# Hybrid diffusion trunk on one core: native products for the first sixteen modulation units, and those of the first FFN set singly between gate and up units

## The chip, the cores and the metric

The kernel runs on one core of a Trainium2 chip. The time is device microseconds of one launch. Three runs of the kernel before gave 2284.51, 2288.08 and 2289.41 us; runs are compared by their medians. A core has TensorE (matmul), VectorE, ScalarE, GpSimd (POOL in the profile) and SyncE, which issues most of the loads. Weights come from HBM by DMA.

## The reference

Two layers work on 384 tokens (128 context, 256 latent). Every layer is FFN, token mixer, FFN, each on modulated input and with a gated residual. The modulation is a product of two conditioning vectors with a weight matrix:

```python
mod_ctx = jnp.einsum('d,lde->le', jax.nn.silu(c_ctx), w_mod) + b_mod
mod_lat = jnp.einsum('bd,lde->lbe', jax.nn.silu(c), w_mod) + b_mod[:, None]

def _layer(x, mod, p, states):
    sh1, sc1, g1, sh2, sc2, g2, sh3, sc3, g3 = jnp.split(mod, N_MOD, axis=-1)
    x = _layernorm(ALPHA * x + 0.5 * g1 * _swiglu(_modulate(x, sh1, sc1), p['ffn_w_gu'][0], p['ffn_w_down'][0]),
                   p['ln_g'][0], p['ln_b'][0])
    ...
```

The model width is 1024 and an FFN is 2816 wide. Nothing can start before sh1 and sc1 of layer 0 are there: 2 x 1024 columns of `w_mod` against two vectors. The change is about these columns, and about one block of modulation columns that is computed within the first FFN.

## The kernel before

All weights are streamed in units of 512 KB, 128 partitions x 1024 fp32, through six buffer sets (`raw`, `whi`, `wlo`). SyncE loads a unit into `raw[s]` when the set is free (`w_used`). ScalarE rounds it into `whi[s]` (a cast to fp32r, line 1228, signal `w_hi`), four units ahead of its use (`AHEAD`). POOL computes `wlo = raw - whi` in the place of `raw` (line 683, signal `w_split`). TensorE multiplies in three products per block, hi*hi, hi*lo and lo*hi, 384 columns wide (lines 716 to 718 for single units, 745 to 747 for the first four of an FFN). A gate/up unit (`gu`) has 8 blocks, so 24 matmuls.

Modulation columns come in three ways. Most are row dot products on VectorE. One block of 512 columns per phase is computed on TensorE in four mod units (`mod_product`, line 725): the conditioning vectors are the stationary operand (4 columns, `cond_s`, hi and lo parts), and the weights move past in 512 columns, so that a 4x512 row comes out in a bank. ScalarE copies it to `modrow`, and a turn of four small matmuls (line 732) makes columns of it, with 2 columns each.

The start stage does the same for the sixteen units of sh1 and sc1 (`U_MOD0`). TensorE's loop over them is at the end of its part of `build`; after every four units ScalarE copies a row (line 1257) and TensorE turns it (`first_turn`, line 1182). The low part of these units is shared: columns from 320 on by VectorE (line 1705, signal `low0`), the first 320 (`LOW0`) by POOL. VectorE waits for the last turn (`turned0`), adds the bias (`adaln`, line 1733), ScalarE modulates x (line 1271) and rounds it (line 1275), VectorE makes the low part (line 1753), and the first FFN starts.

The order of units in the first FFN is a list, `sequence(l)["f1"]`. For layer 0 it is gu0 to gu3, four mod units, gu4, the turn, gu5 and on. gu0 to gu3 run side by side over the eight chunks of the modulated input (`first_units`), so all four sets are held until the end of this stage. A gate unit (even number) and the up unit behind it are a pair; ScalarE takes the tanh of the gate (line 1328), and VectorE multiplies (lines 1830, 1833), which frees the two banks (`gated`). The pairs use banks 0 to 3 in turn. ScalarE and VectorE also prepare banks 4 to 7 with the conditioning rows (`conditioned`) for the row dot products.

Of the kernel before, what the change touches and what calls it, by code (L numbers as in the profile page):

```python
# [34 lines left out]
P = 128  # L35
# [8 lines left out]
MIX = 512  # L44
# [70 lines left out]
def sequence(l):  # L115

    first = parts_of("gu", 0, 4)
    gap, rest = mods(0), parts_of("gu", 4, U_GU)
    return {
        "f1": (first + gap if l == 0 else gap[:3] + first + gap[3:]) + rest[:1] + [("turn", 0, 0)] + rest[1:],  # L120
        "hd": mods(1)[:3] + parts_of("gr", 0, 2) + parts_of("hf", 0, 2) + mods(1)[3:]
        + parts_of("hf", 2, 3) + [("turn", 1, 0)] + parts_of("hf", 3, 8) + parts_of("hq", 0, 4)
        + parts_of("hi", 0, 1) + parts_of("hg", 0, 1),
        "hg": parts_of("mv", 0, 1) + parts_of("mo", 0, 1) + parts_of("mq", 0, 4) + parts_of("mk", 0, 4),
        "n0": parts_of("bg", 0, 2),
        "ml": [(n, b, 0) for n, b in (("xbc", 0), ("bg", 2), ("xbc", 1), ("bg", 3), ("xbc", 2), ("bg", 4),
                                      ("xbc", 3), ("bg", 5), ("xbc", 4), ("xbc", 5))],
        "nm": parts_of("mz", 0, 1),
        "si": parts_of("bg", 6, 12),
        "sp": parts_of("bg", 12, 21),  # L130
        "n2": parts_of("bg", 21, 24),
        "f2": mods(2) + [("turn", 2, 0)],
    }
# [18 lines left out]
assert U_SPLIT[0] % NSET == 0 and PER % NSET == 0  # L152

MOD_ORDER = (2, 3, 4, 5, 6, 7, 8, 0, 1)
LOW0 = UW * 5 // 16


PAR, _n = {}, 0
# [21 lines left out]
def build(nc, ins, outs):  # L180
    ctx = ExitStack()
    with ctx:
# [3 lines left out]
        def at(name, shape, offset, dt=F32):  # L186
            size = int(np.prod(shape[1:])) * (1 if dt == U8 else 4)
            return nc.alloc_sbuf_tensor_at(name, shape, dt, offset=offset), offset + (size + 31) // 32 * 32
# [52 lines left out]
            *[(n, [P, T]) for n in ("tb0", "tb1", "sb0", "sb1", "vb0", "vb1", "sq0", "sq1", "std", "rstd",  # L241
                                    "ht0", "ht1")])
        tb, sbf, vb, sq, ht = (tb0, tb1), (sb0, sb1), (vb0, vb1), (sq0, sq1), (ht0, ht1)
        modrows = (modrow, at("modrow_b", [P, MIX], e0 - 2 * 1536 - 2 * 1536 - 2 * 1536)[0])
        made, e9 = region(e0, *[(f"mrow{i}", [P, D]) for i in range(NM)], ("cnd", [P, 2, D]), ("mprod", [P, D]))
        mrow, cnd, mprod = made[:NM], made[NM], made[NM + 1]
        assert e9 <= 229376
# [87 lines left out]
        def sem(name):  # L335
            return ctx.enter_context(nc.semaphore(name))
# [8 lines left out]
        start_loads = sem("start_loads")  # L345
        stored = sem("stored")
        ready = sem("ready")
        rows0_out = sem("rows0_out")
        low0 = sem("low0")
        turned0 = sem("turned0")  # L350
        row_loaded = [sem(f"row_loaded{i}") for i in range(NM)]
        cnd_loaded = sem("cnd_loaded")
        row_used = sem("row_used")
# [236 lines left out]
        def glob(l, k):  # L590

            return k + (l * U_SPLIT[0] + U_MOD0)

        def in_set(k):
            return (U_MOD0 + k) % NSET

        def unit_split(pe, l, k):
            pe.wait_ge(w_split, glob(l, k + 1))

        def unit_done(eng, l, k):  # L600
            eng.wait_ge(w_used, glob(l, k + (1 + NSET)))
# [1 line left out]
        def each_unit(eng, first, count, body):  # L603

            if count >= PER:
                with eng.Fori(0, count // PER) as i:
                    for m in range(PER):
                        body(lambda n: i * (PER // n), first + m)
            for m in range(count // PER * PER, count):
                body(lambda n: 0, first + m)  # L610
# [69 lines left out]
        @block.gpsimd  # L680
        def _(pool):
            def low(s, w):
                nc.gpsimd.tensor_tensor(wlo[s][:, 0:w], raw[s][:, 0:w], whi[s][:, 0:w].bitcast(F32),  # L683
                                        ALU.subtract).then_inc(w_split, 1)

            def mod_unit(i, m):
                pool.wait_ge(low0, i(1) + (m + 1))
                low(m % NSET, LOW0)

            each_unit(pool, 0, U_MOD0, mod_unit)  # L690
            for l in range(L):
                enter(l)
                def unit(i, k):
                    pool.wait_ge(w_hi, glob(l, i(1) + (k + 1)))
                    low(in_set(k), width(l, k))

                for first, count in ((UF1, U_GU + 4), (UD1, U_DOWN), (UM, U_MIX[l]), (my().UF2, U_GU + 4),
                                     (my().UD2, U_DOWN)):
                    each_unit(pool, first, count, unit)
# [3 lines left out]
        def _(pe):  # L703
# [17 lines left out]
            def mod_product(bank, s, m):  # L721

                for c in range(2):
                    for w in (whi, wlo):
                        last = mm(bank[0:4, :], cond_s[:, 2 * m + c, :], w[s][:, c * MIX:(c + 1) * MIX],
                                  start=(m == 0 and c == 0 and w is whi), stop=(m == 3 and c == 1 and w is wlo))
                return last

            def turn(out):

# [445 lines left out]
                                  True).then_inc(w_used, 1)  # L1176


            def first_turn(g):
                pe.wait_ge(rows0_out, g + 1)  # L1180
                for b in range(4):
                    last = mm(ps[7][:, 8 * g + 2 * b:8 * g + 2 * b + 2], modrows[g % 2][0:4, b * P:(b + 1) * P],
                              pick[0:4, :], start=True, stop=True)
                last.then_inc(turned0, 1)

            for m in range(U_MOD0):
                pe.wait_ge(w_split, m + 1)
                mod_product(ps[m // 4 % 2], m % NSET, m % 4).then_inc(w_used, 1)
                if m % 4 == 3 and m > 3:
                    first_turn(m // 4 - 1)  # L1190
            first_turn(U_MOD0 // 4 - 1)
            pe.wait_ge(start_loads, 16 * (7 + L))
            for l in range(L):
                enter(l)
# [26 lines left out]
        def _(act):  # L1221
# [3 lines left out]
            def round_unit(turn_, s, w=UW):  # L1225

                act.wait_ge(raw_loaded[s], (turn_ + 1) * 16)
                act.copy(whi[s][:, 0:w], raw[s][:, 0:w]).then_inc(w_hi, 1)  # L1228
# [18 lines left out]
            act.wait_ge(ready, 4)  # L1247
            af(lb_w[:, 0:2, :], lb_w[:, 0:2, :], ACT.Exp).then_inc(ready, 1)

            for m in range(AHEAD):  # L1250
                round_unit(0, m)

            def first_row(g):
                act.wait_ge(w_used, 4 * g + 4 + NSET)
                if g >= 2:
                    act.wait_ge(turned0, g - 1)
                act.copy(modrows[g % 2][0:4, :], ps[g % 2][0:4, :]).then_inc(rows0_out, 1)

            for m in range(U_MOD0):
                k = m + AHEAD  # L1260
                round_unit(k // NSET, k % NSET)
                if m % 4 == 1 and m > 4:
                    first_row(m // 4 - 1)
            first_row(U_MOD0 // 4 - 1)

            def modulated(j, n, scale, bias):

# [413 lines left out]
        def _(dve):  # L1681
# [17 lines left out]
            dve.wait_ge(start_v, 3)  # L1699
            tt(lb_w[:, 0:2, :], lb_in[:, :, :], lb_w[:, 2:3, :].to_broadcast([P, 2, 8]),  # L1700
               ALU.subtract).then_inc(ready, 1)
            def mod_unit(i, m):
                s = m % NSET
                dve.wait_ge(w_hi, i(1) + (m + 1))
                tt(wlo[s][:, LOW0:UW], raw[s][:, LOW0:UW], whi[s][:, LOW0:UW].bitcast(F32),
                   ALU.subtract).then_inc(low0, 1)

            each_unit(dve, 0, PER, mod_unit)

            dve.wait_ge(start_loads, 16 * (7 + L))  # L1710
            tt(x[:, :, P:T], x[:, :, P:T], pos[:, :, :], ALU.add)
            for par in pars:
# [9 lines left out]
            dve.wait_ge(start_v, 5)  # L1722
            tt(lbs[:, 1, :], lb_w[:, 1, :], lb_w[:, 3, :], ALU.mult).then_inc(start_v, 1)
            dve.wait_ge(start_v, 6)

            for m in range(PER, U_MOD0):
                mod_unit(lambda n: 0, m)

            def adaln(chunks, src, bias, done):

# [14 lines left out]
                ins_.then_inc(start_v, 1)  # L1745
                dve.wait_ge(start_v, marks["n"])

            dve.wait_ge(turned0, U_MOD0 // 4)
            adaln(MOD_ORDER[7:], ps[7][:, 0:2 * U_MOD0].rearrange("p (a b) -> p a b", b=2), bmod0[:, :], start_done)

            def low(j, n):
# [72 lines left out]
            def ffn(l, j, u0):  # L1824
# [17 lines left out]
                if j == 0:  # L1842
                    for f in range(NF):
                        pair_done(lambda n: 0, f, f % 2, my().made["gu", 2 * f + 1][2][0])
                        if f == 3:
                            conditioned(2 * l)
                        row_blocks(l, "f1", f)
                    layer_rows(l)
                    dve.wait_ge(evac, my().first_evac["turn", 0] + 1 + passed(evac))
                    dve.wait_ge(row_used, rows_until(l, "f1"))  # L1850
                    b0 = PAR["bmod"]
                    adaln(MOD_ORDER[:3], modr[:, 0:U_MOD1, :], pars[now["l"]][:, b0:b0 + U_MOD1], finished)
                    down(l, 2 * j)
                    return
# [574 lines left out]
def laid_out(a):  # L2429
# [4 lines left out]
    def units(w, n):  # L2434
        lead = w.shape[:-2]
        K, N = w.shape[-2:]
        w = w.reshape(*lead, K // P, P, N // n, n)
        return np.moveaxis(w, (-2, -3, -4, -1), (-4, -3, -2, -1)).reshape(*lead, N // n, P, K // P * n)
# [6 lines left out]
    def rows_units(m):  # L2445
        n, K, N = m.shape
        return m.reshape(n, 4, 2, P, N // MIX, MIX).transpose(0, 4, 1, 3, 2, 5).reshape(n, N // MIX, 4, P, KC * P)

    wm = rows_units(a["w_mod"]).reshape(L, 9, KC, P, KC * P)
    bm = a["b_mod"].reshape(L, 9, KC, P)  # L2450

# [1 line left out]
        return np.concatenate([m[:, list(MOD_ORDER[:7])], np.roll(m, -1, 0)[:, list(MOD_ORDER[7:])]], 1).reshape(  # L2453
            L, U_MOD, *m.shape[3:])

    r["w_mod"] = f(wm[0, :2].reshape(U_MOD0, P, KC * P))
    r["bmod0"] = f(bm[0, :2].reshape(U_MOD0, P).T)
    wm = streamed(wm)
    gu = units(a["ffn_w_gu"], P)
# [104 lines left out]
```

## Time and profile before

| | before |
|---|---|
| median of 3 runs | 2288.08 us (2284.51 to 2289.41) |
| profiled execution, its time | 2282.55 us |
| its span | 2280.8 us |
| mean granted TensorE clock | 0.981 |
| TensorE busy | 2154.3 us |
| VectorE, ScalarE, POOL busy | 1378.4, 902.7, 1178.3 us |

A row of a timeline has the start in us, the duration in us, the engine, the line of the kernel, the operation, what it writes and reads, and how many like instructions are merged. In square brackets stands the idle time before it and what ended it. PEld is TensorE's weight load. PEclk and the clock of a stretch are the granted clock of TensorE: 1.00 is 2.4 GHz and 0.50 is 1.2 GHz. A row of a stretch has its bounds and length, then busy time and number of instructions of PE, PEld, VectorE, ScalarE and POOL, then the granted clock, the share of the DMA engines and GB/s. In the view of a tile, a row has shortest, median and longest duration in ns and the first and last start in us.

### The profile page before, as it was taken

The page shows a single profiled execution, that of the slowest core. Times are in us where ns is not written, and L with a number is a line of the kernel's source. Part 1 is how long each engine was busy: PE and PEld are TensorE (multiplying, and loading weights), DVE is VectorE, ACT ScalarE, POOL GpSimd, SP SyncE. Part 2 cuts the span into 40 slices and gives each one's busy share as a digit, 9 for nine tenths or more (in the row PEclk, how much of TensorE's full clock was granted, in tenths as well). Part 3 has the DMA queues.
Part 4 walks back from the last instruction along what each step waited for, and adds up shares of the span by engine and source line. Part 5 has one row for each costly group of instructions (what it writes and reads, how often), then busy time and mean ns, then how long its engine had stood idle before and what let it go on. Part 6 is the DMA issues. An engine that isn't in the chain of part 4 may idle for free.

```text
span 2280.8 us, 32352 instructions
## 1 busy us (share of the span) xinstructions
PE 2154.3 (94%) x12346; PEld 2060.3 (90%) x12346; DVE 1378.4 (60%) x2133; ACT 902.7 (40%) x1376; POOL 1178.3 (52%) x500
## 2 busy tenths in 40 slices
PE   4999998999999998999999999899998999999997
PEld 1899998879989998999989999897898899899997
DVE  4488776765565575786147779694747447554422
ACT  4423227332544526332263222644344462533222
POOL 5555556533343555655556555564424346475552
PEclk8899999999999999999999999999999999999998
DMA  7455674422333334665445668543322333344432
GB/s 283 139 196 196 217 243 138 128 76 83 95 94 97 102 120 139 199 198 158 127 139 185 203 200 273 169 134 94 92 85 84 110 93 111 103 151 125 127 119 69
DMA packets 95730, 324.68 MB, mean 142 GB/s; under 512 B 11120, under 2 KB 17392, under 8 KB 95088
## 3 DMA queue, kind: packets, MB, share of 16 engines
q1 hardware_dynamic: 88272, 313.06, 43.2%
q10 hardware_dynamic: 7328, 9.83, 1.3%
q8 instruction: 89, 1.46, 0.3%
q14 instruction: 41, 0.34, 0.0%
HBM read 318.65 MB, written 4.20 MB: 142 GB/s over the span
## 4 chain that ended last, share of the span: by engine, by line
PE 81%; DVE 8%; ACT 5%; issue 3%; POOL 1%; DMA 1%; SPq 0%; DVEq 0%; ACTq 0%; POOLq 0%
PE ps L716 21%; PE ps L718 21%; PE ps L717 21%; PE ps L866 2%; PE ps L867 2%; PE ps L868 2%; PE ps L917 2%; ACT x L1304 1%; ACT whi L1228 1%; PE ps L1152 1%; PE ps L1153 1%; PE ps L1154 1%; POOL wlo L683 1%; PE ps L1129 1%; ACT ht L1271 1%
## 5 line engine op out<-in xcount | busy, mean ns | idle before, releaser
L683 POOL TENSOR_TENSOR wlo<-raw,whi 128x1024 fp32r<-128x1024 f32 (+2 forms) x496 | 1178.0, 2385 | 1064.5 <-ACT whi L1228 1040.8
L1228 ACT CAST whi<-raw 128x1024 fp32r<-128x1024 f32 (+1 forms) x496 | 511.9, 1037 | 844.4 <-DMA raw<-in_w_f 423.9
L716 PE MATMUL ps<-h_hi,whi 128*128 128x384 f32 x2176 | 736.3, 338 | 13.7 <-DVE vb L1833 5.5
L718 PE MATMUL ps<-h_hi,wlo 128*128 128x384 f32 x2176 | 730.1, 336 | 0.0
L717 PE MATMUL ps<-h_lo,whi 128*128 128x384 f32 x2176 | 730.0, 335 | 0.0
L716 PEld LDWEIGHTS ps<-h_hi,whi 128*128 128x128 f32 x2176 | 410.8, 189 | 20.9 <-POOL wlo L683 8.6
L717 PEld LDWEIGHTS ps<-h_lo,whi 128*128 128x128 f32 x2176 | 410.8, 189 | 1.0 <-issue 1.0
L718 PEld LDWEIGHTS ps<-h_hi,wlo 128*128 128x128 f32 x2176 | 410.5, 189 | 0.0
L1812 DVE SCALAR_TENSOR_TENSOR mprod<-mrow,ps 128x1024 f32<-128x1024 f32 x208 | 253.3, 1218 | 7.4
L716 PE MATMUL ps<-act_hi,whi 128*128 128x384 f32 x704 | 235.8, 335 | 3.6 <-DVE vb L1833 3.6
L718 PE MATMUL ps<-act_hi,wlo 128*128 128x384 f32 x704 | 235.2, 334 | 0.0
L717 PE MATMUL ps<-act_lo,whi 128*128 128x384 f32 x704 | 235.2, 334 | 0.0
L1918 DVE SCALAR_TENSOR_TENSOR x<-ps,mod,x 128x128 f32<-128x128 f32 x96 | 35.5, 413 | 206.6 <-PE ps L718 206.4
L1833 DVE SCALAR_TENSOR_TENSOR vb<-sb,ps 128x384 f32<-128x384 f32 x88 | 48.8, 554 | 147.2 <-PE ps L718 145.4
L716 PEld LDWEIGHTS ps<-act_hi,whi 128*128 128x128 f32 x704 | 132.1, 188 | 4.8 <-issue 4.8
L717 PEld LDWEIGHTS ps<-act_lo,whi 128*128 128x128 f32 x704 | 132.2, 188 | 0.0
L718 PEld LDWEIGHTS ps<-act_hi,wlo 128*128 128x128 f32 x704 | 132.1, 188 | 0.0
L1837 DVE CAST act_hi<-vb 128x384 fp32r<-128x384 f32 (+1 forms) x88 | 125.2, 1423 | 5.4 <-DVE vb L1833 3.1
L1839 DVE TENSOR_TENSOR act_lo<-vb,act_hi 128x384 fp32r<-128x384 f32 (+1 forms) x88 | 124.1, 1411 | 4.8
L1830 DVE SCALAR_TENSOR_TENSOR sb<-tb,ps 128x384 f32<-128x384 f32 x88 | 48.5, 551 | 86.8 <-ACT tb L1328 86.8
L866 PE MATMUL ps<-whi,h_hi 128*128 128x512 f32 x240 | 97.1, 405 | 0.8 <-issue 0.4
L867 PE MATMUL ps<-whi,h_lo 128*128 128x512 f32 x240 | 95.5, 398 | 0.0
(303 smaller groups left out, 2659.6 us busy)
## 6 DMA issues: line engine op xcount, KB each, us to landing
raw<-in_w_f SPq DMA_DIRECT2D x192, 512.0 KB, 3.6
raw<-in_w_in SPq DMA_DIRECT2D x152, 512.0 KB, 3.6
mrow<-in_w_row SPq DMA_DIRECT2D x104, 512.0 KB, 4.5
raw<-in_w_down SPq DMA_DIRECT2D x64, 512.0 KB, 3.6
raw<-in_w_down SPq DMA_DIRECT2D x32, 384.0 KB, 3.3
raw<-in_w_branch SPq DMA_DIRECT2D x24, 512.0 KB, 3.5
raw<-in_w_mod SPq DMA_DIRECT2D x16, 512.0 KB, 5.6
raw<-in_w_out SPq DMA_DIRECT2D x16, 512.0 KB, 3.6
```

The lines of the kernel that those rows point to most:

```text
L683: nc.gpsimd.tensor_tensor(wlo[s][:, 0:w], raw[s][:, 0:w], whi[s][:, 0:w].bitcast(F32), ALU.subtract).then_inc(w_split, 1)
L716: mm(out, hi_, xh[:, xc, :], start=start and n == 0, stop=False)
L717: mm(out, hi_, xl[:, xc, :], start=False, stop=False)
L718: last = mm(out, lo_, xh[:, xc, :], start=False, stop=stop and n == len(chunks) - 1)
L866: mm(out, xh, wh, start=(c == 0), stop=False)
L867: mm(out, xl, wh, start=False, stop=False)
L1228: act.copy(whi[s][:, 0:w], raw[s][:, 0:w]).then_inc(w_hi, 1)
L1812: last = stt(mprod[:, :], mrow[n % NM][:, :], 0.5, bank, ALU.mult, ALU.mult, accum_out=modr[:, u, g:g + 1])
L1830: step(stt(sbf[jj][:, :], tb[jj][:, :], 1.0, ps[2 * jj][:, 0:T], ALU.add, ALU.mult))
L1833: stt(vb[jj][:, :], sbf[jj][:, :], 0.5, ps[2 * jj + 1][:, 0:T], ALU.mult, ALU.mult).then_inc(gated, 1)
L1837: step(cp(act_hi[:, at_f, :], vb[jj][:, :].unsqueeze(1)))
L1839: tt(act_lo[:, at_f, :], vb[jj][:, :].unsqueeze(1), act_hi[:, at_f, :].bitcast(F32), ALU.subtract).then_inc(act_done, 1)
```

## The change

The sixteen units of the start are laid out in another way in memory, as 8 blocks of 128 x 128. TensorE multiplies each block as it was loaded, in fp32, with the raw weights as the stationary operand and the two conditioning vectors as moving columns; sixteen pairs of columns accumulate in bank 7, and there are no rows and no turns. ScalarE, VectorE and POOL have no part in these units any more. A unit's set is free when TensorE has multiplied it. ScalarE rounds the first four units of the FFN before it modulates, as it did.

The order of the first FFN of layer 0 becomes gu0 to gu3, gu4, mod, gu5, mod, gu6, mod, gu7, mod, gu8, turn, gu9 and on. In layer 1 the order stays.

```diff
-        "f1": (first + gap if l == 0 else gap[:3] + first + gap[3:]) + rest[:1] + [("turn", 0, 0)] + rest[1:],
+        "f1": first + [p for pair in zip(rest[:4], gap) for p in pair] + rest[4:5] + [("turn", 0, 0)] + rest[5:]
+        if l == 0 else gap[:3] + first + gap[3:] + rest[:1] + [("turn", 0, 0)] + rest[1:],
...
+        def rounded(l, k):
+            return k + l * U_SPLIT[0]
+
         def unit_split(pe, l, k):
-            pe.wait_ge(w_split, glob(l, k + 1))
+            pe.wait_ge(w_split, rounded(l, k + 1))
...
-            def mod_unit(i, m):
-                pool.wait_ge(low0, i(1) + (m + 1))
-                low(m % NSET, LOW0)
-
-            each_unit(pool, 0, U_MOD0, mod_unit)
...
-                    pool.wait_ge(w_hi, glob(l, i(1) + (k + 1)))
+                    pool.wait_ge(w_hi, rounded(l, i(1) + (k + 1)))
...
+            def first_product(m):
+
+                pe.wait_ge(raw_loaded[m % NSET], 16 * (m // NSET + 1))
+                for c in range(KC):
+                    last = mm(ps[7][:, 2 * m:2 * m + 2], raw[m % NSET][:, c * P:(c + 1) * P], cond[:, c, :],
+                              start=(m == 0 and c == 0), stop=(m == U_MOD0 - 1 and c == KC - 1),
+                              skip_group_check=True)
+                last.then_inc(w_used, 1)
...
-            def first_turn(g):
-                pe.wait_ge(rows0_out, g + 1)
-                for b in range(4):
-                    last = mm(ps[7][:, 8 * g + 2 * b:8 * g + 2 * b + 2], modrows[g % 2][0:4, b * P:(b + 1) * P],
-                              pick[0:4, :], start=True, stop=True)
-                last.then_inc(turned0, 1)
-
+            pe.wait_ge(ready, 3)
             for m in range(U_MOD0):
-                pe.wait_ge(w_split, m + 1)
-                mod_product(ps[m // 4 % 2], m % NSET, m % 4).then_inc(w_used, 1)
-                if m % 4 == 3 and m > 3:
-                    first_turn(m // 4 - 1)
-            first_turn(U_MOD0 // 4 - 1)
+                first_product(m)
...
-            for m in range(AHEAD):
-                round_unit(0, m)
...
-            for m in range(U_MOD0):
-                k = m + AHEAD
+            for k in range(U_MOD0, U_MOD0 + AHEAD):
                 round_unit(k // NSET, k % NSET)
-                if m % 4 == 1 and m > 4:
-                    first_row(m // 4 - 1)
-            first_row(U_MOD0 // 4 - 1)
...
-            each_unit(dve, 0, PER, mod_unit)
...
-            dve.wait_ge(turned0, U_MOD0 // 4)
+            dve.wait_ge(w_used, NSET + U_MOD0)
...
-                        if f == 3:
+                        if f == (4 if l == 0 else 3):
                             conditioned(2 * l)
...
+    r["w_mod"] = f(units(a["w_mod"], P)[0, :U_MOD0])
```

How the rows stand on TensorE at the start, before (`whi_55` to `whi_60` are the six rounded buffers, `wlo_61` and on their low parts):

```order
L725 MATMUL ps<-whi_55,cond_s 4x512 [waits w_split,start_v,cond_loaded]
L725 MATMUL ps<-wlo_61,cond_s 4x512
L725 MATMUL ps<-whi_55,cond_s 4x512
L725 MATMUL ps<-wlo_61,cond_s 4x512
L725 MATMUL ps<-whi_56,cond_s 4x512 [waits w_split]
```

and in the changed kernel (`raw_49` to `raw_54` are the six buffers that DMA fills):

```order
L727 MATMUL ps<-cond,raw_49 128x2 [waits ready,raw_loaded0,start_v,cond_loaded]
L727 MATMUL ps<-cond,raw_49 128x2 x7
L727 MATMUL ps<-cond,raw_50 128x2 [waits raw_loaded1]
L727 MATMUL ps<-cond,raw_50 128x2 x7
L727 MATMUL ps<-cond,raw_51 128x2 [waits raw_loaded2]
```

Four wide matmuls per unit behind a wait for the split became eight narrow ones behind a wait for the load.

On ScalarE behind the modulation in the first FFN, before (casts are units 5 and on; `tb` is the tanh of a pair, `modrow` the row of the mod units):

```order
L1228 CAST whi_58<-raw_52 128x1024 [waits raw_loaded3]
L1328 ACTIVATE tb_100<-ps 128x384 [waits gated,w_used]
L1228 CAST whi_59<-raw_53 128x1024 [waits raw_loaded4]
L1228 CAST whi_60<-raw_54 128x1024 [waits raw_loaded5]
L1328 ACTIVATE tb_101<-ps 128x384 [waits gated,w_used]
L1228 CAST whi_55<-raw_49 128x1024 [waits raw_loaded0]
L1228 CAST whi_56<-raw_50 128x1024 [waits raw_loaded1]
L1228 CAST whi_57<-raw_51 128x1024 [waits raw_loaded2]
L1228 CAST whi_58<-raw_52 128x1024 [waits raw_loaded3]
L1465 COPY modrow<-ps 4x512 [waits w_used]
```

and in the changed kernel:

```order
L1221 CAST whi_58<-raw_52 128x1024 [waits raw_loaded3]
L1308 ACTIVATE tb_100<-ps 128x384 [waits gated,w_used]
L1221 CAST whi_59<-raw_53 128x1024 [waits raw_loaded4]
L1221 CAST whi_60<-raw_54 128x1024 [waits raw_loaded5]
L1308 ACTIVATE tb_101<-ps 128x384 [waits gated,w_used]
L1221 CAST whi_55<-raw_49 128x1024 [waits raw_loaded0]
L1221 CAST whi_56<-raw_50 128x1024 [waits raw_loaded1]
L1221 CAST whi_57<-raw_51 128x1024 [waits raw_loaded2]
L1308 ACTIVATE tb_100<-ps 128x384 [waits gated,w_used]
L1221 CAST whi_58<-raw_52 128x1024 [waits raw_loaded3]
```

The first two pairs keep their places; the tanh of the third pair now comes behind three casts and ahead of the row's copy.

## Rows read from the trace of the kernel before

**Rows 1.** The page: TensorE's busy tenths and its clock in 40 slices.

```profile
PE   4999998999999998999999999899998999999997
PEclk8899999999999999999999999999999999999998
```

**Rows 2.** Timeline of TensorE, 0 to 62 us.

```profile
15.97 0.59 PE L725 MATMUL ps<-whi,cond_s 128*4 128x512 f32 x1 [15.97 <-POOL wlo L683]
...
21.63 0.49 PE L725 MATMUL ps<-whi,cond_s 128*4 128x512 f32 x1 [0.38 <-POOL wlo L683]
...
50.87 1.86 PE L1182 MATMUL ps<-pick,modrow_b 4*128 4x2 f32 x8 [3.23 <-ACT modrow_b L1257]
56.25 0.66 PE L745 MATMUL ps<-h_hi,whi 128*128 128x384 f32 x1 [3.52 <-DVE h_lo L1753]
...
59.27 0.41 PE L745 MATMUL ps<-h_hi,whi 128*128 128x384 f32 x1
```

**Rows 3.** The tile raw: its first load, and all its loads to 60 us.

```profile
L621 SPq DMA_DIRECT2D raw<-in_w_mod x1: 433/433/433, 3.0 to 3.0; - x1
DMA to landing us min/median/max: 9.8/9.8/9.8
...
DMA to landing us min/median/max: 3.5/5.3/16.2
```

**Rows 4.** Weight loads of narrow products, one timeline from four starts.

```profile
51.03 1.61 PEld L1182 LDWEIGHTS ps<-pick,modrow_b 4*128 4x128 f32 x7
...
52.10 0.54 PEld L1182 LDWEIGHTS ps<-pick,modrow_b 4*128 4x128 f32 x2
...
344.54 1.31 PEld L754 LDWEIGHTS ps<-mean_w,tb 128*128 128x128 f32 x11
...
345.54 0.30 PEld L754 LDWEIGHTS ps<-mean_w,tb 128*128 128x128 f32 x2
```

**Rows 5.** Busy time and clock by stretch, and the turn in the second.

```profile
24.00:28.00 4.00, 2.11 (x8) 0.52 (x8) 2.51 (x3) 3.28 (x4) 1.82 (x3) 1.00 1.03 410
...
45.60:48.80 3.20, 2.04 (x12) 1.13 (x10) 0.00 (x0) 1.05 (x1) 3.20 (x3) 0.98 0.75 239
49.00:59.00 10.00, 4.61 (x17) 4.55 (x18) 1.68 (x5) 6.55 (x12) 5.42 (x3) 0.51 0.19 73
...
2262.00:2264.10 2.10, 2.06 (x18) 2.06 (x18) 0.49 (x3) 0.78 (x2) 0.00 (x0) 1.00 0.00 0
2264.40:2270.00 5.60, 1.65 (x6) 1.35 (x6) 4.78 (x10) 0.00 (x0) 0.00 (x0) 0.50 0.00 0
...
46.59 1.05 PE L1182 MATMUL ps<-pick,modrow 4*128 4x2 f32 x8
```

**Rows 6.** Timeline of TensorE, 72 to 112 us.

```profile
74.43 0.40 PE L725 MATMUL ps<-whi,cond_s 128*4 128x512 f32 x1
...
75.36 0.40 PE L725 MATMUL ps<-whi,cond_s 128*4 128x512 f32 x1
...
80.24 0.59 PE L725 MATMUL ps<-whi,cond_s 128*4 128x512 f32 x1 [3.79 <-POOL wlo L683]
...
85.02 0.69 PE L716 MATMUL ps<-h_hi,whi 128*128 128x384 f32 x1 [0.58 <-POOL wlo L683]
...
89.98 0.41 PE L716 MATMUL ps<-h_hi,whi 128*128 128x384 f32 x1
...
92.70 0.45 PE L716 MATMUL ps<-h_hi,whi 128*128 128x384 f32 x1
...
109.45 0.33 PE L716 MATMUL ps<-h_hi,whi 128*128 128x384 f32 x1
```

**Rows 7.** Timelines of ScalarE, VectorE and POOL, 72 to 96 us.

```profile
76.72 1.04 ACT L1228 CAST whi<-raw 128x1024 fp32r<-128x1024 f32 x1 [3.16 <-DMA raw<-in_w_f]
...
74.26 0.56 DVE L1833 SCALAR_TENSOR_TENSOR vb<-sb,ps 128x384 f32<-128x384 f32 x1
...
77.84 16.79 POOL L683 TENSOR_TENSOR wlo<-raw,whi 128x1024 fp32r<-128x1024 f32 x7 [7.88 <-ACT whi L1228]
```

More of the change, by code:

```diff
@@ L154 @@
 MOD_ORDER = (2, 3, 4, 5, 6, 7, 8, 0, 1)
-LOW0 = UW * 5 // 16
 PAR, _n = {}, 0
@@ L243, in build @@
         tb, sbf, vb, sq, ht = (tb0, tb1), (sb0, sb1), (vb0, vb1), (sq0, sq1), (ht0, ht1)
-        modrows = (modrow, at("modrow_b", [P, MIX], e0 - 2 * 1536 - 2 * 1536 - 2 * 1536)[0])
         made, e9 = region(e0, *[(f"mrow{i}", [P, D]) for i in range(NM)], ("cnd", [P, 2, D]), ("mprod", [P, D]))
@@ L347, in build @@
         ready = sem("ready")
-        rows0_out = sem("rows0_out")
-        low0 = sem("low0")
-        turned0 = sem("turned0")
         row_loaded = [sem(f"row_loaded{i}") for i in range(NM)]
@@ L1248, in _ @@
             af(lb_w[:, 0:2, :], lb_w[:, 0:2, :], ACT.Exp).then_inc(ready, 1)
-            for m in range(AHEAD):
-                round_unit(0, m)
[L1253 to L1257, printed above, removed]
-            for m in range(U_MOD0):
-                k = m + AHEAD
+            for k in range(U_MOD0, U_MOD0 + AHEAD):
                 round_unit(k // NSET, k % NSET)
-                if m % 4 == 1 and m > 4:
-                    first_row(m // 4 - 1)
-            first_row(U_MOD0 // 4 - 1)
             def modulated(j, n, scale, bias):
@@ L1701, in _ @@
                ALU.subtract).then_inc(ready, 1)
[L1702 to L1706, printed above, removed]
-            each_unit(dve, 0, PER, mod_unit)
             dve.wait_ge(start_loads, 16 * (7 + L))
@@ L1724, in _ @@
             dve.wait_ge(start_v, 6)
-            for m in range(PER, U_MOD0):
-                mod_unit(lambda n: 0, m)
             def adaln(chunks, src, bias, done):
@@ L2454, in streamed @@
             L, U_MOD, *m.shape[3:])
-    r["w_mod"] = f(wm[0, :2].reshape(U_MOD0, P, KC * P))
     r["bmod0"] = f(bm[0, :2].reshape(U_MOD0, P).T)
```

## The prediction

> **What bounds the kernel now.** I read the page first. TensorE is busy for 2154.3 of 2280.8 us (94%), and the rows by slice show where it is not: the first slice has 4 tenths, nearly all others 9, and the granted clock is below full in the first two slices [rows 1]. So a change at the start is worth what it does there; from about 110 us on TensorE runs nearly without a break, and what other engines are spared is worth nothing.
>
> I then read TensorE's timeline from 0 to 62 us [rows 2]. The first product of the conditioning stage starts at 15.97 us, the last turn (four small matmuls that put the result rows into columns) ends at 50.87 + 1.86 = 52.73 us, and the first product of the first FFN starts at 56.25 us. In between the engine is short of split weights: each idle piece ends with POOL's low part. Between 52.73 and 56.25 lies a fixed chain: VectorE adds the bias, ScalarE modulates the first chunk and rounds it, VectorE makes its low part, 3.5 us.
>
> Last I read TensorE's timeline between the fourth gate/up unit and the tenth [rows 6]. The four units that are worked side by side end where the first mod product starts, at 74.43 us. Two mod units are ready and take 1.9 us; then the engine sits idle for 3.8 us, because every other set was held by the four units. The loads into them come when the four are done; ScalarE casts the first at 76.72, and POOL has its low part at 80.24 [rows 6, 7]. When work comes back the clock is at its lower level: the mod product lasts 0.59 instead of 0.40 us, and it is back at 0.41 and less only at 89.98. The tenth gate/up unit (gu9) starts at 109.45.
>
> **Part 1: native products.** Removed from the start are 16 casts on ScalarE, 16 low parts on VectorE and POOL, 64 wide matmuls and 16 small ones in turns. Nothing of this matters but TensorE's own end. Added are 16 x 8 matmuls with a raw 128x128 block as stationary operand and two moving columns. A native fp32 matmul shows as two weight loads and two matmul records (a turn is four calls and eight records) [rows 2], so a unit is 16 loads.
>
> The trace has no 128x128 by 2 columns at the start, but it has near ones. At the lower clock (1.2 GHz), the turn at 50.87: from its load at 51.03 to that at 52.10 five steps go by, 0.214 us each [rows 4]. At the higher clock (2.4 GHz), column sums with 128x128 stationary and 1 moving column: nine steps from 344.54 to 345.54, 0.111 us each [rows 4]. The step halves with the clock, so it is the array that sets it. A unit is then 16 x 0.214 = 3.42 us at 1.2 GHz or 16 x 0.111 = 1.78 us at 2.4 GHz; the 16 units are 54.8 or 28.4 us. For the upper bound I take the turn's busy time by record, 1.86 / 8 = 0.232 us, 59.5 us in all.
>
> The Trainium skill gives another price: TensorE: Matmul & The Clock Gate, LDWEIGHTS, has a load last its columns divided by 1.2 GHz, 107 ns for 128. By that estimate the 256 loads take 27 us at either clock. The row at 2.4 GHz agrees (0.111 us); the row at 1.2 GHz shows twice that, and the measurement decides.
>
> **Which clock?** This is where the forecast is decided. The engine is cold when it starts: the first wide product lasts 0.59 us, as the one at 80.24 [rows 2, 6]. What do narrow products do to the clock? From 24 to 28 us wide products keep TensorE busy for only 2.11 of 4 us, and the clock stays at 1.00. From 45.6 to 48.8 it is busy for 2.04 of 3.2 us, a larger share, but half of that is the turn with its two columns, and the next 10 us are granted 0.51. Near the end of the program, from 2262 to 2264.1, it is busy for 2.06 of 2.10 us with nothing but narrow matmuls (1 and 128 columns, on full 128x128 stationary operands), and from 2264.4 the clock is 0.50 [rows 5]. So a stream of narrow products does not hold the higher clock, though the engine is busy. It should not raise it either: I take 1.2 GHz for the whole stage.
>
> The first load lands at 3.0 + 9.8 = 12.8 us [rows 3], and ScalarE and VectorE have the conditioning vector by then: start at 12.9, end at 12.9 + 54.8 = 67.7 us, against 52.73 before: **15.0 us later** (19.8 by the upper bound). The loads keep up: loads took 5.3 us in the median, at most 16.2 at the very start [rows 3], and five further sets are in hand while one is worked for 3.42 us. The chain of 3.5 us follows unchanged, to 71.2. The split of the first four FFN units hides behind the products: the fourth one's set comes free after 14 products, at 60.8, and with 5.3 for the load, 1.0 for the cast and 2.4 for POOL it is ready at 69.5. That cover is 1.7 us thick.
>
> The FFN then starts cold, as it did. Before, it took 59.27 - 56.25 = 3.0 us until the clock rose [rows 2]; after the gap at 80 us dense products needed 89.98 - 85.02 = 5.0 us [rows 6]. Half of the time is lost in either case: 0 to 1.0 us more than before, I take **0.5 us**.
>
> **Part 2: mod units one by one between gate and up units.** In the sets that are ready at the end of the four lie now gu4 and one mod unit instead of two mod units. From the end of the four, in us: gu4 waits for its bank until VectorE has read it (74.26 + 0.56 = 74.82 before, so 0.4) [rows 7], 4.17 for gu4 (the 96 matmuls between 92.70 and 109.45 take 0.174 us each, and a unit has 24), 0.93 for the mod unit (74.43 to 75.36): 5.5 [rows 6]. The next unit's low part is there at 80.24 - 74.43 = 5.8, a wait of 0.3 in the place of 3.8. Then four more gate/up units (16.7), three mod units (2.8) and the turn (1.05 before, 1.0 to the next start): gu9 starts at 26.3. POOL needs 16.79 / 7 = 2.40 us a unit [rows 7]; from 5.8 on its sixth further unit (gu8, the last before the turn) is ready at 20.2, wanted at 21.1. It does not bind. Before, gu9 started at 109.45 - 74.43 = 35.0. **8.8 us earlier**: 3.5 of idle time, the later short waits, and the half-speed stretch to 89.98, which has no idle time to start from. Bounds: 9.5 with no waits at all; 7 if POOL's thin lead is lost and the waits come back as 2 us. VectorE's conditioning rows move behind the pair of gu8 and gu9, where their first user stands anyway: 0.
>
> **Sum:** 15.0 + 0.5 - 8.8 = +6.7 us. Against the profiled execution's 2282.55 us that is 2289.3; that one was 5.5 us under the median of three, 2288.08, and runs are compared by medians: **2294.8 us**. Bounds: 15.0 + 0 - 9.5 = +5.5 and 19.8 + 1.0 - 7 = +13.8.
>
> **Rivals.**
> (a) *The clock rises on the narrow products* (faster). Before, it rose at 21.6, 5.6 us after the first product [rows 2]; do narrow ones the same, 26 steps pass by 18.5 us and the other 230 take 25.5, so the products end at 44.0 and the chain at 47.5. Then POOL is the limit: its four low parts of 2.4 us, the first set free at 35.1 and loaded and cast by 41.4, end at 51.0, 5.2 us before 56.25. With part 2 that is -14.0: 2274. It decides from a step under about 0.19 us in the mean: there part 1 costs less than part 2 gives. For it speaks that the engine would be 100% busy for long, which no row shows for so narrow work; against it [rows 5].
> The Trainium skill states the rule behind it: TensorE: Matmul & The Clock Gate, What's actually happening, says that the clock is throttled by default and that activity releases it, judged by how busy the engine has been. If busy means what the profile calls busy, this rival wins; the fall after 2264 us speaks against that reading.
> (b) *Part 2 gives little*: ScalarE's queue holds the tanh of the second pair behind casts that wait for loads, gu6 waits for its bank, the idle time returns one unit later with the fall of the clock. Then +15.5: 2303.6. Against it: of the two casts ahead of that tanh the first was done at 76.72 + 1.04 = 77.8, 3.3 us after the four units [rows 7], and gu6 wants the bank only at 10.9.
> (c) *The two parts cancel* within 4.6 us: a step of 0.20 us, or a gain of 10 us in part 2, just beyond its bound.
>
> **How the numbers follow.** Forecast (slower, +5.5 to +13.8) 0.78; (a) 0.13; (b) 0.05; (c) 0.04. Medians of this kernel scatter by -3.6 to +1.3 us around 2288.08, and about 0.2% (4.6 us) is what a measurement can tell from no change; a part of the forecast's low end, some 0.04, falls under it. Faster 0.13, same 0.08, slower 0.79. The range leaves (a) out, takes the forecast with its upper bound and the scatter below it: 2287.5 to 2302.5.
>
> **What would show it.** In the changed kernel's trace: loads of raw blocks at 0.214 us steps and a granted clock of 0.50 from 13 to about 68 us; the first FFN product near 71; no idle time over 0.5 us and full clock between the fourth and the tenth gate/up unit, 26 us apart. The prediction falls if the steps go to 0.11 us after some time, if the stage ends before 62 us, or if an idle piece of 3 us stands behind the first interleaved pair.

## The result and the profile after

| | before | after |
|---|---|---|
| median | 2286.18 us (5 runs, 2284.51 to 2289.41) | 2299.32 us (5 runs, 2292.56 to 2300.26) |
| ratio of the runs | | 1.0047 (95% interval 1.003 to 1.0063) |
| profiled execution, its time | 2282.55 us | 2292.56 us |
| its span | 2280.8 us | 2290.8 us |

The change makes the kernel slower, by 10.7 us after the ratio (6.9 to 14.4), about half a per cent. The forecast was 6.7 us slower, and the measured 2299.3 lies in its range of 2287.5 to 2302.5. Two more runs of the kernel before have brought its median from 2288.08 to 2286.18 us.

The page's lines that answer to [rows 1]:

```profile
PE   7999999999989998999999999999999999999997
PEclk9999999999999999999999999999999999999999
```

TensorE's first slice went from 4 to 7 tenths busy, and the kernel is slower: a busy share says nothing of worth. The clock line reads 9 in every slice, though the first part ran at the lower level. In the traces of this case the clock column reads full up to the clock's first fall; the steps below and two experiments show what it was.

TensorE's timeline from 0 to 72 us, and its weight loads (merged), answer to [rows 2]:

```profile
13.06 54.75 PE L727 MATMUL ps<-cond,raw 128*128 128x2 f32 x256 [13.06 <-DMA raw<-in_w_mod]
71.25 0.66 PE L748 MATMUL ps<-h_hi,whi 128*128 128x384 f32 x1 [3.45 <-DVE h_lo L1722]
...
13.03 54.69 PEld L727 LDWEIGHTS ps<-cond,raw 128*128 128x128 f32 x256 [13.03 <-issue]
```

There are 256 loads in 54.69 us, 0.214 us each, without a gap: the pitch (start to start) of a narrow product at 1.2 GHz [rows 4]. The FFN starts at 71.25 instead of 56.25.

ScalarE's, POOL's and VectorE's timelines say who waits there:

```profile
64.54 1.04 ACT L1221 CAST whi<-raw 128x1024 fp32r<-128x1024 f32 x1 [2.10 <-DMA raw<-in_w_f]
...
65.66 2.35 POOL L682 TENSOR_TENSOR wlo<-raw,whi 128x1024 fp32r<-128x1024 f32 x1 [0.79 <-ACT whi L1221]
...
67.91 0.19 DVE L1702 TENSOR_TENSOR mod<-ps,bmod 128x32 f32<-128x32 f32 x1 [44.74 <-PE ps L727]
```

The last of the four low parts is ready at 68.0, 3.2 us before it is wanted. All other engines wait for TensorE.

Behind the four units that run side by side (TensorE's timeline, answering to [rows 6]):

```profile
89.92 0.41 PE L710 MATMUL ps<-h_hi,whi 128*128 128x384 f32 x1 [0.37 <-DVE vb L1802]
...
95.49 0.44 PE L710 MATMUL ps<-h_hi,whi 128*128 128x384 f32 x1 [0.22 <-POOL wlo L682]
...
116.19 0.45 PE L710 MATMUL ps<-h_hi,whi 128*128 128x384 f32 x1
```

These are the first matmuls of gu4, gu5 and gu9. The idle pieces are 0.37 and 0.22 us in the place of 3.79, every duration is that of full clock, and gu9 starts 116.19 - (89.92 - 0.37) = 26.6 us after the end of the four, 35.0 before. gu9 is 6.74 us later than before.

### The profile page after: what moved, and what is told of

The parts are those of the page before. It is cut to its first block, busy times and chain, and to the rows that moved or that the text cites. A ratio compares the mean times of both kernels' runs of the same rounds, so it can differ in the third digit from the quotient of the medians.

```text
span 2290.8 us, 32620 instructions
## 1 busy us (share of the span) xinstructions
PE 2182.7 (95%) x12506; PEld 2105.8 (92%) x12506; DVE 1361.5 (59%) x2117; ACT 884.8 (39%) x1356; POOL 1157.9 (51%) x484
## 4 chain that ended last, share of the span: by engine, by line
PE 69%; issue 11%; DVE 8%; POOL 7%; ACT 5%; DMA 0%; POOLq 0%; ACTq 0%; DVEq 0%; SPq 0%
PE ps L710 17%; PE ps L711 17%; PE ps L712 17%; POOL wlo L682 7%; PE ps L869 2%; PE ps L870 2%; PE ps L871 2%; PE ps L920 2%; ACT x L1284 1%; PE ps L1155 1%; PE ps L1157 1%; PE ps L1156 1%; ACT whi L1221 1%; PE ps L1132 1%; ACT ht L1251 1%
## 5 line engine op out<-in xcount | busy, mean ns | idle before, releaser
L682 POOL TENSOR_TENSOR wlo<-raw,whi 128x1024 fp32r<-128x1024 f32 (+1 forms) x480 | 1157.7, 2422 | 1095.6 <-ACT whi L1221 1095.0
L1221 ACT CAST whi<-raw 128x1024 fp32r<-128x1024 f32 (+1 forms) x480 | 495.2, 1036 | 874.7 <-DMA raw<-in_w_f 463.6
```

## The experiments

**Each part alone.** First the new order on the kernel before, with native products left out:

```diff
-        "f1": (first + gap if l == 0 else gap[:3] + first + gap[3:]) + rest[:1] + [("turn", 0, 0)] + rest[1:],
+        "f1": first + [p for pair in zip(rest[:4], gap) for p in pair] + rest[4:5] + [("turn", 0, 0)] + rest[5:]
+        if l == 0 else gap[:3] + first + gap[3:] + rest[:1] + [("turn", 0, 0)] + rest[1:],
...
-                        if f == 3:
+                        if f == (4 if l == 0 else 3):
```

> The kernel before with the new order of the first FFN of layer 0 alone (mod units one by one between gate and up units); the start stage is as before. Theory (the two parts add, each with the price of the forecast): gu9 starts 8.8 us earlier after the end of the first four units, near 100.7 us instead of 109.45, and the time falls by 8.8 us against the kernel before, give or take 2 us for stretches of low clock later in the program. Rival (the order gains only behind the late start): less than 4 us.

Measured: 2279.8 us, ratio 0.9971 (0.996 to 0.9982), so 6.6 us faster (4.1 to 9.1). Its timeline of TensorE:

```profile
56.58 0.66 PE L746 MATMUL ps<-h_hi,whi 128*128 128x384 f32 x1 [5.20 <-DVE h_lo L1754]
...
62.48 0.41 PE L746 MATMUL ps<-h_hi,whi 128*128 128x384 f32 x1
...
76.61 0.41 PE L717 MATMUL ps<-h_hi,whi 128*128 128x384 f32 x1 [0.36 <-DVE vb L1834]
...
102.71 0.45 PE L717 MATMUL ps<-h_hi,whi 128*128 128x384 f32 x1
```

From the end of the four (76.25) to gu9 are 26.5 us, so the order gives 8.5 us there, against 8.8 forecast. gu9 itself came at 102.7, not 100.7: in this execution the clock rose 5.9 us after the FFN's start instead of 3.0, which costs 1.5 us, and the FFN started 0.3 us later. The time fell by 6.6 us where 8.8 give or take 2 was expected, just under that; in the traced execution these 1.8 us at the start are most of the gap. The rival (under 4 us) is out.

Then the changed kernel with the old order, so the diff above the other way round:

> The changed kernel with the old order of the first FFN: native products in the start stage alone. Theory: the products end at 67.9 us, the first FFN product comes at 71.3 (15.0 us later than before), the idle time of 3.8 us and the half-speed stretch at the mod units are back, and gu9 starts near 125. The time rises by 15 us. If the 4 to 6 us that the changed kernel lost beyond the forecast are a lasting effect of the late start, then it rises by 19 to 21 us instead.

Measured: 2301.09 us, ratio 1.0065 (1.0051 to 1.0078), 14.9 us slower (11.7 to 17.8). Its timeline of TensorE:

```profile
71.41 0.66 PE L747 MATMUL ps<-h_hi,whi 128*128 128x384 f32 x1 [3.44 <-DVE h_lo L1721]
...
95.13 0.59 PE L718 MATMUL ps<-whi,cond_s 128*4 128x512 f32 x1 [3.63 <-POOL wlo L681]
...
107.58 0.45 PE L709 MATMUL ps<-h_hi,whi 128*128 128x384 f32 x1
```

The idle piece of 3.6 us and the slow mod product behind it are back, and gu5 starts at 107.58, 14.9 us after the 92.70 of before. So native products cost 15 and the order gives 7 to 9. The two add within the intervals: 14.9 - 6.6 = 8.3 us, against 10.7 for both. The expectation also said that the time would rise by 19 to 21 us if the late start had a lasting effect further on; it did not.

**Does a narrow product hold the clock?** 56 wide products on a constant tile keep TensorE busy before the first load lands; nothing reads their result:

```diff
+            def wide(count):
+
+                for _ in range(count):
+                    mm(ps[6][:, 0:T], h_lo[:, 0, 0:P], h_lo[:, 1, :], start=True, stop=True)
+
+            pe.wait_ge(warm, 1)
+            wide(56)
...
+            nc.vector.memset(h_lo[:, 0:2, :].bitcast(F32), 1.0).then_inc(warm, 1)
```

> The changed kernel, with 56 wide products (384 columns, on a constant tile, result unused) on the idle TensorE before the first load lands. Theory (narrow products do not hold the higher clock): the wide ones bring the clock up before 12.8 us, the narrow ones begin at steps of 0.11 us, fall to 0.214 within some 7 us, and stay there; the stage ends near 65 us. Rival (any busy TensorE holds the clock, only the rise was missing): steps of 0.11 us to the end, the stage ends near 42 us.

Measured in one execution: 2291.82 us. The stretches, and the weight loads in two pieces:

```profile
18.00:40.00 22.00, 22.00 (x105) 22.00 (x106) 3.52 (x9) 0.00 (x0) 0.00 (x0) 0.50 0.71 247
40.00:65.00 25.00, 25.00 (x119) 25.00 (x119) 0.00 (x0) 4.18 (x4) 8.60 (x4) 0.50 0.52 162
...
14.35 3.43 PEld L736 LDWEIGHTS ps<-cond,raw 128*128 128x128 f32 x30
...
17.81 47.42 PEld L736 LDWEIGHTS ps<-cond,raw 128*128 128x128 f32 x223
```

For 3.4 us the loads come at 0.114 us, then at 0.213 to the end, with TensorE busy for 22.00 of 22 and 25.00 of 25 us and the granted clock at 0.50. This is the cleanest sight of it: an engine that is busy all the time, granted half the clock. The rival's end at 42 us is out; the stage ended at 65.5.

Then wide products among the narrow ones:

```diff
                 last.then_inc(w_used, 1)
+                if m < U_MOD0 - 1:
+                    wide(6)
```

> As the run before, and also six wide products (384 columns, unused) behind each of the first fifteen units of narrow ones. Theory (moving columns hold the clock): a unit is 16 x 0.111 + 6 x 0.174 = 2.8 us, the stage ends near 58 us although it has 90 products more, 10 us before the changed kernel's 67.9. Rival (the clock stays low whatever stands between): 3.42 + 6 x 0.32 = 5.3 us a unit, the stage ends near 96 us.

Measured in one execution: 2323.59 us, and my expectation missed:

```profile
17.20:40.00 22.80, 22.80 (x97) 22.80 (x96) 3.52 (x9) 0.00 (x0) 0.00 (x0) 0.50 0.56 201
```

Six wide ones were too few; the clock fell at 17 us as without them, and the stage ended at 94.4, near the rival's 96. Either wide products do not help at all, or there were too few. Twenty tell:

```diff
-                    wide(6)
+                    wide(20)
```

> As the run with a warm start and six wide products behind each of the first fifteen units, with twenty in place of six (six were too few: the clock fell at 17 us all the same). Theory (the clock goes by the columns that move, and narrow products among enough wide ones run at full clock): a unit of narrow products takes 16 x 0.111 = 1.8 us and its wide ones 3.5 us, and the stage ends near 96 us. Rival (narrow products bring the clock down whatever stands between): 3.4 + 6.4 = 9.8 us a unit, the stage ends near 164 us.

Measured in one execution: 2323.39 us. A stretch, the weight loads of the narrow products by form, and the last sixteen steps in TensorE's timeline:

```profile
17.00:40.00 23.00, 23.00 (x157) 23.00 (x156) 3.52 (x9) 0.00 (x0) 0.00 (x0) 1.00 0.56 206
...
L736 PEld LDWEIGHTS ps<-cond,raw x256: 187/192/192, 13.7 to 94.3; 128*128 128x128 f32 x128
...
92.70 1.84 PE L736 MATMUL ps<-cond,raw 128*128 128x2 f32 x16
```

The clock is granted in full to 95 us. The column reads so up to the first fall in any case, but the pitch says the same: the last sixteen steps take 1.84 us with their tail, where sixteen at 1.2 GHz took 3.41 in the run with six. The last narrow load starts at 94.3 where the products were expected to end near 96, and 210 more wide products than in the run before cost nothing. So narrow products ran at full clock with twenty wide ones behind every sixteen steps, and at half with six.

**The same products with the weights moving.** If it matters that so few columns move, the cure is to exchange the operands: two native matmuls of 512 columns a unit, with the conditioning vectors stationary.

```diff
-                for c in range(KC):
-                    last = mm(ps[7][:, 2 * m:2 * m + 2], raw[m % NSET][:, c * P:(c + 1) * P], cond[:, c, :],
-                              start=(m == 0 and c == 0), stop=(m == U_MOD0 - 1 and c == KC - 1),
-                              skip_group_check=True)
+                for c in range(2):
+                    last = mm(ps[m // 4 % 2][0:2, :], cond[:, 2 * (m % 4) + c, :],
+                              raw[m % NSET][:, c * MIX:(c + 1) * MIX], start=(m % 4 == 0 and c == 0),
+                              stop=(m % 4 == 3 and c == 1))
                 last.then_inc(w_used, 1)
...
+                if m % 4 == 3 and m > 3:
+                    first_turn(m // 4 - 1)
+            first_turn(U_MOD0 // 4 - 1)
```

> The changed kernel with the operands of the sixteen native products exchanged: the raw weights move past in 512 columns (two native fp32 matmuls a unit instead of eight), the two conditioning vectors are stationary, and rows and turns are back. No split, as in the change. Theory (moving columns hold the clock): once the clock is up a unit takes some 1.8 us, the sixteen end near 44 us, the FFN starts near 52 us behind POOL's fourth low part instead of at 71.3, and the time falls by some 18 us against the changed kernel: 2275 to 2281, near the order alone (2279.8) or under it. Rival (native fp32 work is slow in itself, whatever moves): 3.4 us a unit, end near 68 us, no gain.

Measured: 2277.01 us, ratio 0.9963 (0.995 to 0.9976). Timeline of TensorE:

```profile
38.62 7.03 PE L730 MATMUL ps<-raw,cond 128*2 128x512 f32 x16
45.57 1.05 PE L738 MATMUL ps<-pick,modrow 2*128 2x2 f32 x8
...
52.60 0.66 PE L758 MATMUL ps<-h_hi,whi 128*128 128x384 f32 x1 [5.08 <-DVE h_lo L1745]
```

A matmul is two records here too, so the 16 records are four units: 1.7 us a unit, what narrow ones take at 2.4 GHz (1.78), and the clock stays up. The products end at 45.6 instead of 67.9, the FFN starts at 52.6. The rival is out. Wide products move more columns and also load weights less often; no run here separates the two, so which of them holds the clock is not shown. One thing of the expectation was wrong: POOL's fourth low part was ready at 51.9, and what ended TensorE's wait was VectorE's low part of the first chunk.

Next, low parts shared between VectorE and POOL:

```diff
+                if l == 0:
+                    for k in range(4):
+                        pool.wait_ge(low0, k + 1)
+                        low(in_set(k), LOW0)
...
+            def shared_low(k):
+                s = in_set(k)
+                dve.wait_ge(w_hi, k + 1)
+                tt(wlo[s][:, LOW0:UW], raw[s][:, LOW0:UW], whi[s][:, LOW0:UW].bitcast(F32),
+                   ALU.subtract).then_inc(low0, 1)
```

> As the run before, with the low parts of the first four FFN units shared by VectorE (704 of 1024 columns) and POOL, as the kernel before shared those of the start. Theory (with wide moving weights POOL's four low parts are what the FFN start waits for): the FFN starts 2 to 3 us earlier than in the run before, and the time falls by as much. Rival (the rows, the turn and the modulation end last): no difference.

Measured: 2276.47 us, ratio 0.9958 (0.9943 to 0.9973). The FFN starts at 51.15, 1.45 us earlier; the intervals of the two runs overlap, so the time doesn't tell them apart. The same step of VectorE in three kernels, the changed one, the one without sharing and the one with it, shows how most of it came:

```profile
68.14 0.18 DVE L1706 TENSOR_SCALAR mod<-mod 128x16 f32<-128x16 f32 x1
```

```profile
47.85 1.80 DVE L1729 TENSOR_SCALAR mod<-mod 128x16 f32<-128x16 f32 x1
```

```profile
47.34 0.83 DVE L1735 TENSOR_SCALAR mod<-mod 128x16 f32<-128x16 f32 x1
```

In the changed kernel POOL had nothing to do beside it. Without sharing, POOL is at work on an instruction from 47.28 to 49.62, and the step ends at 49.65. With sharing, POOL's instruction is a piece of 0.86 us that ends at 48.15, and the step ends at 48.17. So it ended when POOL's instruction did, and sharing made that shorter by 0.97 us. The other 0.5 us are not the sharing's: in that execution the clock rose earlier, so the last turn started 0.9 us earlier (45.57 instead of 46.49).

Last, that kernel with wide products before the first load (as above, 50 of them):

> The kernel with moving weights and shared low parts (2276.5 us), and 50 wide products on the idle TensorE before the first load lands. Theory: the products of the sixteen units start at full clock, which takes 2 to 3 us off them; the rate at which loads land (1.3 to 1.5 us a unit) is not in the way at 1.72 us a unit. The FFN starts near 49 us instead of 51.15, and the time falls by some 2 us: 2272 to 2276. Rival (the loads set the pace): no difference.

Measured: 2275.17 us, ratio 0.9949 (0.9931 to 0.9967).

```profile
21.94 1.88 PE L745 MATMUL ps<-raw,cond 128*2 128x512 f32 x4 [0.33 <-DMA raw<-in_w_mod]
24.03 3.60 PE L745 MATMUL ps<-raw,cond 128*2 128x512 f32 x8 [0.21 <-DMA raw<-in_w_mod]
...
49.92 0.66 PE L773 MATMUL ps<-h_hi,whi 128*128 128x384 f32 x1 [4.55 <-DVE h_lo L1769]
```

The FFN starts 1.2 us earlier, not 2 to 3. There was less to gain than expected: in the run before, the first 32 records took 15.7 us (13.08 to 28.78), where 32 at 0.434 us are 13.9, so the cold start cost 1.8 us. And 0.5 of it went into two waits for loads, so both readings hold in part. In the medians it is not told from the run before. Against the kernel before it is 11.7 us faster (7.5 to 15.8), and some 22 us faster than the change by the two ratios.

**Where the other 4 us are.** The trace accounts for 6.74 us to the start of gu9; the ratio says 10.7. The same kernel once more:

> The changed kernel itself once more. Its first five times lay 7 to 14 us above the kernel before, where the trace accounts for 6.7 us up to the tenth gate/up unit. Theory (the rest is how often the clock falls later in the program, which differs from execution to execution): the ratio is between 1.003 and 1.006, and the times that are longer have the lower mean clock. Rival (a lasting loss of 4 us or more by the change): the ratio stays at 1.0047 or above.

Measured: 2295.68 us, ratio 1.0046 (1.0029 to 1.0064). That lies within the theory's bounds and 0.0001 under the rival's, so it does not tell the two apart. The theory's other half holds: the longest of the six executions (2298.78 us) has the lowest mean clock, 0.983, and the shortest (2290.13 us) the highest, 0.988. The forecast's 6.7 us lie at the lower edge of both intervals, so a part of the 4 us may be scatter. What is real of them lies behind gu9. The layer norms' broadcasts are milestones. At the first, at 351.44 us in the kernel before, the changed kernel still lags by 6.9 us, as at gu9. Two later ones start at 1455.18 and 1972.41 in the kernel before. Timelines of TensorE, the changed kernel and then its repetition:

```profile
1460.64 0.91 PE L769 MATMUL ps<-ident,std 128*128 128x128 f32 x6
1983.19 0.91 PE L769 MATMUL ps<-ident,std 128*128 128x128 f32 x6
```

```profile
1458.68 0.91 PE L769 MATMUL ps<-ident,std 128*128 128x128 f32 x6
1980.82 0.91 PE L769 MATMUL ps<-ident,std 128*128 128x128 f32 x6
```

The lag is 5.5 and 3.5 us at the first of these two, 10.8 and 8.4 at the second. Between 1450 and 1980 us the granted clock of the kernel before was this, and that of the changed one:

```profile
1450.00:1980.00 530.00, 498.87 (x2899) 466.15 (x2897) 325.05 (x550) 235.27 (x407) 246.00 (x100) 0.99 0.35 105
```

```profile
1450.00:1980.00 530.00, 499.69 (x2878) 469.34 (x2877) 324.10 (x542) 231.72 (x398) 245.93 (x99) 0.98 0.33 103
```

One hundredth of 530 us is 5.3 us of clock at full rate, as much as the lag grows (the two figures are rounded, so it may be anything from nearly none to twice that). Nothing that the diff touches runs there. Nor does the change alone show this growth: between these two milestones the kernel before takes 517.2 us, and every other trace of this case 519.6 to 525.2, the one with the order alone 520.0. So the traced execution of the kernel before, which as a whole is 3.6 us under its median, was a quick one there, and a lag against it says more than the change costs.

If the low stretches hang on where pauses fall in time, a shift alone should move them about:

```diff
+                if m == 8:
+                    pe.wait_ge(start_loads, 16 * (7 + L))
+                    for c in range(4):
+                        mm(ps[6][:, 0:2], ident[:, :], cond[:, c, :], start=True, stop=True)
```

> The changed kernel with four more narrow native products (unused) behind the ninth unit: 8 steps of 0.214 us, so everything behind them comes 1.7 us later and nothing else changes. If the later falls of the clock depend on where pauses of TensorE lie in time, the median moves by something between -2 and +5 us against the changed kernel, and the stretches of low clock stand elsewhere; if they do not, it moves by 1.7 us with the same number of low stretches.

Measured: 2298.3 us, ratio 1.006 (1.0042 to 1.0079); against the repetition on the same chip 2.6 us more in the median, where 1.7 were put in. The intervals do not tell 2.6 from 1.7. The low stretches do stand elsewhere. From 1195 to 1202 us, the changed kernel and then the shifted one, with the first matmul behind the pause in each:

```profile
1195.00:1202.00 7.00, 6.83 (x40) 6.59 (x41) 6.76 (x7) 5.50 (x9) 6.69 (x3) 1.00 0.71 262
...
1195.17 0.41 PE L710 MATMUL ps<-h_hi,whi 128*128 128x384 f32 x1 [2.23 <-DVE vb L1802]
```

```profile
1195.00:1202.00 7.00, 6.63 (x31) 6.41 (x31) 5.67 (x7) 4.38 (x6) 6.33 (x3) 0.76 0.55 225
...
1195.37 0.41 PE L710 MATMUL ps<-h_hi,whi 128*128 128x384 f32 x1 [2.21 <-DVE vb L1806]
```

Behind a pause of 2.2 us at the same place of the program the clock falls in one and not in the other. But that the shift did it is not shown: by then the two executions are only 0.2 us apart, and the changed kernel's two executions differ in the same way (from 340 to 380 us one was granted 0.96, the other 1.00). So the low stretches differ between executions of one kernel too, and some microseconds hang on them.

Whether the 4 us are only that stays open, but two things on record narrow it. The late start alone hardly brings them: with native products alone the FFN starts as late, and the time rose by 14.9 us, what the trace shows at gu5. And the kernels with moving weights, which start early, lack time too. Their gu9 starts at 97.43, 95.93 and 95.06 us, so 12.0, 13.5 and 14.4 us earlier than before, and their ratios give 8.5 (5.5 to 11.4), 9.6 (6.2 to 13.0) and 11.7 us. So all kernels with both a new start and the new order lose some 3 to 5 us behind gu9, and the two with one part alone lose none that shows (6.7 us earlier at gu9 and 6.6 faster; 14.9 later at gu5 and 14.9 slower). With one traced execution of each kernel, and intervals of 3 us or more to either side, this is a hint, and no run here says why.

## Why the prediction was right

The direction and both parts came out as worked out, and rival (a), which would have made it faster by 14 us, did not happen. The size came out at gu9; at the median it is 10.7 us where 6.7 were forecast. That 2299.3 lies in the range is in part luck: its upper end had room for a slower step of 0.232 us, which did not occur, and the later loss, for which it had no term, fell into that room.

- **What bounds.** That TensorE's own end at the start is what counts, and that the work spared on ScalarE, VectorE and POOL is worth nothing: right. They wait for TensorE until 67.9 us.
- **Part 1.** Step 0.214 us, right to the digit; products from 13.06 to 67.8 (12.9 to 67.7 forecast); FFN at 71.25 (71.2). The cost at the start is 15.0 us as forecast. The upper bound by 0.232 us was not needed.
- **The Trainium skill's price.** The Trainium skill, TensorE: Matmul & The Clock Gate, LDWEIGHTS, gives 107 ns for a load of 128 columns. The trace agrees at 2.4 GHz (pitch 0.107 to 0.114 us) and not at 1.2 GHz (0.214 us).
- **Which clock.** The step on which everything hung, and right, with the run that started at full clock as its proof. The forecast had less ground for it than it said: behind the turn at 46.59 TensorE was idle from 47.64 to 50.87 [rows 2, 5], so the 0.51 of the next stretch shows nothing of narrow products, and only the rows near the end of the program spoke for it. The Trainium skill, TensorE: Matmul & The Clock Gate, What's actually happening, lets activity release the throttle. The trace agrees only if activity is not the busy share of the profile: TensorE was busy for 25.00 of 25 us and was granted 0.50, and 1.00 when wide products came between or the weights moved.
- **Cover of the four splits.** 1.7 us forecast, 3.2 measured, because the loads took less than the 5.3 us taken for them. It hid the splits in either case.
- **Cold start of the FFN.** 0.5 us taken, 0.1 measured: the four units took 18.3 us against 18.2. In the repetition of the changed kernel they took 19.0, and in the run with the order alone the same place cost 1.5 us more. So the bound of 1.0 was too tight, and the 0.1 is a matter of chance.
- **Part 2.** 8.8 us forecast, 8.4 measured (35.0 - 26.6), 8.5 in the run with it alone; the waits were 0.37 and 0.22 us (0.4 and 0.3).
- **The sum.** 15.0 + 0.1 - 8.4 = 6.7 at gu9, the forecast's 6.7; that it agrees to the tenth is luck, two misses of 0.4 us that cancel. The step that was short is the last one, from the profiled execution to the median: I took all that comes later as unchanged. It added 4 us after the ratio, and 6.4 by the bare medians (13.1 in all). What the clock does later in the program belongs into the range as a term of its own: 20 executions of the kernel before, run beside the later experiments, lie between 2280.1 and 2291.1 us.
- **Slips of the working.** The upper bound of part 1 is 19.7 us, not 19.8, and part 2 comes to 8.7 by its own terms. In rival (c) a gain of 10 us in part 2 would leave +5.5, outside the 4.6 us that it names; it takes 10.9. The -3.6 to +1.3 us are single runs, not medians, and with them the stated bounds give a range of 2290.0 to 2301.9. None of this changes the outcome.

## What to carry to other kernels

Before weights are made the stationary operand of a product with few moving columns, ask what it does to TensorE's clock: a long run of such products is granted half of it, however busy the engine is (0.50 with TensorE busy for 25.00 of 25 us). With the operands exchanged, the same native fp32 products held the full clock and took 1.7 us a unit against 3.4, and that turned a loss of 15 us at the start into a gain. And where mod units or other short work can be set between long units, it is worth the idle time and the half-speed stretch behind it: of the 8.5 us here less than half was the idle piece.

## What the runs showed of the hardware

- Narrow native products (128x128 stationary, 2 columns moving) were granted 0.50 of the clock while TensorE was busy for 47 us on end. With six wide products (384 columns) behind every sixteen steps it was 0.50 too, with twenty 1.00.
- A native fp32 matmul of 512 moving columns is two records of 0.43 us pitch at full clock (16 in 6.95 us); one of 2 columns on 128x128 weights is two of 0.107 us (16 in 1.71, with twenty wide products between) to 0.114 us (30 in 3.43, behind the warm start). For 128x1024 weights against two vectors that is 1.7 and 1.8 us.
- Up to the first fall of the clock in a trace the granted clock reads 1.00, whatever it was: in the changed kernel from 13 to 74 us, which ran at 1.2 GHz, as the 0.214 us pitch and then the 0.52 us of the first FFN products show (0.33 at full clock).
- A VectorE operation on 128x16 elements took 0.18 us with POOL idle, and 1.80 and 0.83 us beside a POOL instruction; both times it ended within 0.03 us of the end of that instruction.
